# The order of turns, value products, copies, normalising and maxima within a step of the attention

### Which function is being tuned?

```python
def attend(q, k, v, scale):
    ...
    def block(qblk):
        s = jnp.einsum('bqgrd,bkgd->bgrqk', qblk.astype(jnp.float32), kf) * scale
        p = jax.nn.softmax(s, axis=-1)
        return jnp.einsum('bgrqk,bkgv->bqgrv', p, vf)

    o = lax.map(block, qb)
    ...
    # in trunk_layer
    y_a = attend(aq..., ak, av, A_HEAD_DIM ** -0.5)
    o1 = attend(cq[:, :, :, 0:1], ck[:, :, :, 0], cv, C_HEAD_DIM ** -0.5)
    o2 = attend(cq[:, :, :, 1:2], ck[:, :, :, 1], cv, C_HEAD_DIM ** -0.5)
    y_c = (rms_norm((o1 - lam * o2)[:, :, :, 0], p['c_subln_g']) * (1.0 - lam_init))
```

### Which lines change?

In iteration g each engine takes its pieces in another order. TensorE: scores(g), then the second turn of g-2 (it was of g-3), then the value products of g-3, then the first turn of g-1 (it was of g-2, and ahead of the value products). ScalarE: the copies follow the turns, one step earlier each. VectorE: the output copies and normalise(g-1) come ahead of maxima(g) instead of behind it.

```diff
@@ TensorE
                 for g in range(NG + 3):
                     if g < NG:
                         scores(g)
-                    if g >= 3:
-                        turn(g - 3, 1)
                     if 0 <= g - 2 < NG:
-                        turn(g - 2, 0)
+                        turn(g - 2, 1)
                     if g >= 3 and (g - 3) % NS not in (2, 4):
                         weigh(g - 3)
+                    if 0 <= g - 1 < NG:
+                        turn(g - 1, 0)
@@ ScalarE
                 for g in range(NG + 3):
-                    if g >= 3:
-                        keep_turned(g - 3, 1)
+                    if 0 <= g - 2 < NG:
+                        keep_turned(g - 2, 1)
                     if g < NG:
                         exponentials(g)
-                    if 0 <= g - 2 < NG:
-                        keep_turned(g - 2, 0)
+                    if 0 <= g - 1 < NG:
+                        keep_turned(g - 1, 0)
@@ VectorE
                 for g in range(NG + 1):
-                    if g < NG:
-                        maxima(g)
-                    if g >= NS and g % NS == 3:
+                    if g % NS == 5:
+                        outputs(g // NS, 0)
+                    if g > NS and g % NS == 3:
                         outputs(g // NS - 1, 1)
                     if g:
                         normalise(g - 1)
-                    if g % NS == 5:
-                        outputs(g // NS, 0)
+                    if g < NG:
+                        maxima(g)
                 outputs(NT - 1, 1)
```

### Where does the old version spend its time?

How to read it: one execution, slowest core, us unless ns; L and a number is a source line. 1 busy time by engine, 2 the same in 40 slices (tenths; PEclk the granted TensorE clock), 3 DMA queues, 4 the chain that set the end, 5 groups by cost and what they waited for, 6 DMA issues and landing times.

```text
span 2749.2 us, 43334 instructions
## 1 busy us (share of the span) xinstructions
PE 2541.6 (92%) x18502; PEld 2356.8 (86%) x18502; DVE 1336.9 (49%) x2037; ACT 939.9 (34%) x1306; POOL 2.2 (0%) x6
## 2 busy tenths in 40 slices
PE   4999877999999899998989997879999989999898
PEld 2988655888999899998989884568899989999898
DVE  3123266886644545554231324678775445555521
ACT  4134345222142532333242434542213334233411
POOL 0000000000000000000000000000000000000000
PEclk7999878999999999999999997999999999999999
DMA  8445200221233122222244340011222322222121
GB/s 292 156 143 183 82 1 1 52 54 50 58 99 102 55 70 76 76 62 81 74 146 127 100 144 26 1 29 49 51 63 72 121 62 62 77 76 72 54 74 70
DMA packets 322759, 222.77 MB, mean 81 GB/s; under 512 B 17520, under 2 KB 320688, under 8 KB 321712
## 3 DMA queue, kind: packets, MB, share of 16 engines
q1 hardware_dynamic: 317200, 203.45, 25.4%
q10 hardware_dynamic: 5408, 17.13, 1.7%
HBM read 211.51 MB, written 9.04 MB: 80 GB/s over the span
## 4 chain that ended last, share of the span: by engine, by line
PE 85%; DVE 5%; ACT 5%; issue 2%; DMA 1%; SPq 0%; ACTq 0%; POOLq 0%; DVEq 0%; POOL 0%
PE PS L571 23%; PE PS L573 23%; PE PS L572 23%; PE PS L817 3%; PE PS L739 2%; PE PS L712 2%; PE PS L725 2%; PE PS L595 2%; PE PS L560 1%; DVE RING_split L1432 1%; PE PS L714 1%; ACT HH_split L983 1%; PE PS L853 1%; DVE NMX L1511 1%; ACT WORK L985 1%
## 5 line engine op out<-in xcount | busy, mean ns | idle before, releaser
L571 PE MATMUL PS<-HH_split,WHI_split 128*128 128x320 f32 x3552 | 1119.7, 315 | 44.7 <-DVE HL_split L1418 17.7
L573 PE MATMUL PS<-HH_split,RING_split 128*128 128x320 f32 x3552 | 1103.6, 311 | 0.0
L572 PE MATMUL PS<-HL_split,WHI_split 128*128 128x320 f32 x3296 | 1024.5, 311 | 0.0
L571 PEld LDWEIGHTS PS<-HH_split,WHI_split 128*128 128x128 f32 x3552 | 673.0, 189 | 66.9 <-issue 57.3
L573 PEld LDWEIGHTS PS<-HH_split,RING_split 128*128 128x128 f32 x3552 | 672.6, 189 | 0.0
L572 PEld LDWEIGHTS PS<-HL_split,WHI_split 128*128 128x128 f32 x3296 | 625.1, 190 | 2.4 <-issue 2.4
L1432 DVE TENSOR_TENSOR RING_split<-RING,WHI_split 128x1024 fp32r<-128x1024 f32 (+2 forms) x200 | 274.4, 1373 | 499.7 <-ACT WHI_split L1220 230.6
L572 PE MATMUL PS<-ZT_split,WHI_split 128*128 128x320 f32 x1216 | 378.0, 311 | 0.0
L572 PEld LDWEIGHTS PS<-ZT_split,WHI_split 128*128 128x128 f32 x1216 | 230.6, 190 | 0.0
L1220 ACT ACTIVATE WHI_split<-RING 128x1024 fp32r<-128x1024 f32 x88 | 93.3, 1060 | 290.6 <-PE PS L573 290.6
L571 PE MATMUL PS<-V_split,WHI_split 128*128 128x320 f32 x544 | 172.3, 317 | 19.9 <-DVE ZT_split L1787 15.1
(11 more groups left out here) (181 smaller groups left out, 2781.8 us busy)
## 6 DMA issues: line engine op xcount, KB each, us to landing
RING<-in_w_in SPq DMA_DIRECT2D x112, 512.0 KB, 4.0
RING<-in_w_ada SPq DMA_DIRECT2D x96, 512.0 KB, 6.0
RING<-in_w_up SPq DMA_DIRECT2D x88, 512.0 KB, 5.0
RING<-in_w_down SPq DMA_DIRECT2D x32, 384.0 KB, 3.6
RING<-in_w_down SPq DMA_DIRECT2D x32, 320.0 KB, 4.0
RING<-in_w_branch SPq DMA_DIRECT2D x64, 128.0 KB, 4.1
RING<-in_w_out SPq DMA_DIRECT2D x16, 512.0 KB, 4.1
x_kept<-BIG ACTq DMA_DIRECT2D x2, 2560.0 KB, 9.8
```

Source lines behind the costliest of these rows:

```text
L571: release(pe.matmul(out, w_hi, hi[:, a:b], start=begin, stop=False), fresh and a == 0)
L572: pe.matmul(out, w_hi, lo[:, a:b], start=False, stop=False)
L573: ins = pe.matmul(out, w_lo, hi[:, a:b], start=False, stop=end)
```

### How fast was the old version?

| | |
|---|---|
| time, median of 3 runs | 2751.46 us (2750.52 to 2757.59) |
| profiled execution, own time | 2750.94 us |
| its span | 2749.2 us |
| mean granted TensorE clock | 0.956 |
| PE busy | 2541.6 us (92%) |
| PE weight loads busy | 2356.8 us (86%) |
| DVE busy | 1336.9 us (49%) |
| ACT busy | 939.9 us (34%) |
| chain that ended last | PE 85%, DVE 5%, ACT 5%, issue 2%, DMA 1% |

### What was predicted before the run?

Each attention step was bounded by the loop from scores to next scores or by TensorE's own work; -1.1 + 0.4 + 0.8 + 0.1 = +0.2 us a tile, 1.6 us over eight tiles, gave 2752 us, range 2740 to 2763.

### Faster or slower?

Run time stayed within half a per cent, down by 0.3%.

The changed kernel takes 2743.88 us (median of 20 runs, 2736.33 to 2755.63), the kernel before 2752.3 us (20 runs, 2748.02 to 2757.59). The ratio is 0.997, 95% interval 0.996 to 0.998: 0.3% faster, 8.4 us by the medians. The profiled execution took 2740.03 us, its span is 2738.3 us, the mean granted TensorE clock 0.957. That execution is among the faster ones; before it was 2750.94 us.

What follows compares the result with a forecast made beforehand.

Steps and rivals of the forecast that it cites:

- the sum is taken over one full tile of about 31 us, of which the program has eight: Attention: one full tile stands for all eight, each changing by +0.2 us, 1.6 us in all.
- the steps of 5.6 us: Attention steps with two turns back to back: value products fill the 0.99 us copy wait, gaining about 1.1 us a tile.
- the loop: Bound on an attention step: scores, first maximum, two exponentials, next scores, 4.5 us; the other bound is TensorE's own work.
- Normalising ahead of the maxima: Last step of a tile: normalising takes 1.92 us beside scores of 1.6 us, so it grows from 4.5 to 4.9 us.
- The steps after an idle wait: Step after 2.15 us idle, with slow matmuls and one more turn: 5.3 becomes 6.1 us; first step changes by 0.1 us.
- the slower one: Slow stretches after idle waits grow over value products and both turns: 1.5 us a tile more, 2764 us; slower, chance 0.18.
- the faster one: Slow stretches vanish as TensorE's idle time is spread: 1.3 us a tile less, 2741 us; over 0.3% faster, chance 0.22.
- The sum of a tile behind the first: Full attention tile: -1.1 + 0.4 + 0.8 + 0.1 = +0.2 us on about 31 us.

### Why was the prediction wrong?

The prediction was 2752 us, range 2740 to 2763, no change to speak of (chance 0.6), with a sum of +0.2 us a tile over eight tiles alike, 1.6 us slower in all. Measured: 2743.88 us, 0.3% faster (0.2% to 0.4%). The time lies in the range; the direction is not the one forecast. The main cause of the outcome is the first attention tile of each layer: with the new order there alone the kernel gained 5.5 us (ratio 0.9978, 0.9969 to 0.9986), with it in the other tiles alone nothing that could be measured (0.9998, 0.9987 to 1.0008). In the trace of the kernel with the new order in the first tile alone, the first tiles give 5.5 us and the unchanged tiles behind them take 2.9 back by longer slow stretches, which the median over its runs already holds.

- **The step that failed: "the sum is taken over one full tile of about 31 us, of which the program has eight".** It gave the first tile of each layer +0.2 us; they measured -2.5 and -3.2 us. Six of the eight tiles are as it says. The first of each layer is not: the three-deep pipeline fills, TensorE idles between its scores and runs at 1.2 GHz (granted clock 0.50 in at least three of its six steps). In iteration 3 it had two turns, a wait of 0.99 us and the first value products in a row behind the scores, 9.60 us, and in iteration 4 the same again, 6.28 and 5.59 us. With the change the value products stand in the wait, the clock is full before iteration 3 ends, and iteration 4 has a turn less: 7.44 and 7.49 us, then 4.51 and 4.50. The turns that this moves forward stand in iterations 1 and 2, where TensorE idled. The first tiles went from 39.6 and 39.0 us to 37.1 and 35.7. So it is in part the mechanism that the prediction had for the steps of 5.6 us, worth more where TensorE's own slow work and not the loop bounds the step. The windows at 329 to 369 us before would have shown a tile of 39.6 us. The fifth tile, of 128 keys, was left out of the sum without a reason; it takes 0.8 us more over both layers.
- **The steps with the copy's wait.** Two steps of a tile waited 0.99 us for ScalarE's copy of a turned matrix, and the value products were to fill that wait. They were to fall from 5.6 us each to 5.15 and 4.9, bound by the loop; they take 5.02 and 4.74 us. Right in mechanism, and 0.3 us a tile better than said. TensorE waits 0.40 us for the exponentials there and no longer for the copy.
- **Normalising ahead of the maxima.** The last step of a tile, bound by the loop from scores over maximum and exponentials to the next scores, was to grow from 4.5 to 4.9 us; it takes 4.74. The first maximum starts 1.83 us behind the scores, where I had put the whole 1.92 us of normalising and a delay. Normalising starts together with the scores, and by the timeline the maximum starts 0.1 us before it has ended.
- **The steps after an idle wait.** The third step of a tile was to take 6.1 us every time. It took 5.02 us in four tiles and 7.77 us in two, on average 5.94 us; the first step took 5.9 us in four and 4.75 us in two, 5.5 us on average against 5.4 said. The averages were met by luck: neither step once took what was said, since the slow stretches no longer come in every tile at the same place. In the third step each rival has its share: in two tiles the slow stretch grows to cover the value products, as the slower one said, and in four it is gone, as the faster one said.
- **The sum of a tile behind the first** was to be 31.1 us; it is 30.46 us on average (29.9, 32.7, 28.8 in the first layer), against 30.87 in five tiles before and 33.02 in one. That is 4.6 us over six tiles in these two executions, 2.5 without the odd tile, and the fifth tiles give 0.8 us back. Over many runs less is seen: with the new order in these tiles alone the interval holds anything from 3.6 us faster to 2.2 us slower.
- **The faster rival, "if they vanish because TensorE's idle time is spread", 2741 us,** is close to the time for another reason. The slow stretches did not vanish. With TensorE's idle time filled by 12 transposes in two steps of each tile they nearly did: the kernel before then took 2734.84 us and 29.23 us a tile, the changed one 2727.14 us and 28.6 to 29.8. Unfilled, the slow clock costs 1.6 us a tile before (30.87 - 29.23; 2.0 with the odd tile) and 1.7 us after (30.46 - 28.8): the change moved this cost, and that it lessened it is not shown.
- **Both halves were needed,** which the prediction left out. With TensorE's and ScalarE's new order alone the kernel took 2826.83 us (2.7% slower), since the early turn then waits for a normalising that comes after two maxima (a wait of 1.81 us in one step); with VectorE's alone 2769.85 us (0.6% slower), since the output copy, waiting for value products that come last, holds up the maxima (first maximum 2.31 us behind the scores).

The Trainium skill's page "TensorE: Matmul & The Clock Gate", section "What's actually happening", says that a monitor sets the array's clock by how busy TensorE has been recently, 1.2 GHz when idle and 2.4 GHz when busy. The traces agree that the fall comes with idle time and that filling it holds the clock: 1.00 through whole tiles of the filled kernel of before, against 0.89 unfilled. The length of a single wait did not decide it: after the same 2.14 us the clock was up at 375.99 us and down at 405.91.

What remains open is what decides between these two. Single executions of the changed kernel lie 19 us apart (2736.33 to 2755.63), those of the kernel before within 10 us, and the time goes with the clock: the mean granted clock was 0.961 in the fastest of the 20 runs and 0.951 in the slowest. Four runs of each filled kernel lay within 4.4 and 2.4 us. Open too is how the gain of the first tile divides between the closed wait, the turns made earlier and the earlier rise of the clock, which no run separates, and whether the 5.5 us of the first tile and what the others give add up to the 8.4 us of the whole; the intervals allow it.

### What carries over to other kernels?

Sum the filling of a pipeline apart from its steady round: a turn made one iteration earlier cost nothing here in a step that idled (5.88 us with and without it), and the first tile, six of thirty steps, gave 5.5 us where all the steady rounds gave nothing that the runs can show. When two engines' orders are changed together, price each half on both engines' waits: each half alone made this kernel slower. And where a tile's time varies by a clock that falls after idle waits, compare the kernels once with the idle time filled; the filling itself was worth 17 to 20 us here, about twice the change or more.

### What did the runs show of the hardware?

Adding 12 transposes to TensorE in steps where it idled for 2.1 us, 192 in all in two layers, made the program faster: 2755.11 to 2734.84 us for the kernel before, 2743.88 to 2727.14 us for the changed one (the 2743.88 us is from another series, in which the kernel before took 2752.3). The granted clock of a full tile of the kernel before rose from 0.89 to 1.00, and its steps of 5.33 us became 4.51 us. In the changed kernel the clock also fell between short waits: it was 1.00 from 391 to 392 us and 0.50 from 393 us on, TensorE had waited 0.92 and 0.41 us in that step, and the turn at 392.75 us took 1.54 us. There the slow stretch began before the longer wait at the end of the step (1.23 us), not after it.
